# Moving a two-chunk SiLU branch from behind the attention of a layer into its fourth pair

### What does this kernel compute?

```python
for l in range(DEPTH_2):                       # 2 layers, 512 tokens, width 1024
    proj = h @ w_in[l]
    a_in, b_q, b_k, b_v, c_in, d_cq, d_ckv, d_kr = jnp.split(proj, SPLIT_POINTS, axis=-1)
    a = a_in[..., :GROUP_W] * jax.nn.sigmoid(a_in[..., GROUP_W:])
    a = depthwise_conv(a, conv_a_w[l], conv_a_b[l])
    o_a = jax.nn.silu(layer_norm(a, ln_a_g[l], ln_a_b[l]))       # 256 channels: the branch that is moved
    ...
    o_b = blocked_attention(q, k, v, HEAD_DIM ** -0.5).reshape(bsz, seq, GROUP_W)
    ...
    o_c = u * sv.reshape(bsz, seq, GROUP_W)
    ...
    o_d = blocked_attention(q_full[:, :, :, None, :], k_full, v_d,
                            (MLA_NOPE + MLA_ROPE) ** -0.5).reshape(bsz, seq, GROUP_W)
    mix = jnp.concatenate([o_a, o_b, o_c, o_d], axis=-1) @ w_out[l]
    h = layer_norm(DEEPNORM_ALPHA * h + mix, ln_mix_g[l], ln_mix_b[l])
```

### Which lines change?

ScalarE's Silu of the two chunks of o_a, the copies to their high parts and the table load back to logarithm and exponential move from behind the attention to its step for pair 3. The explicit early load of the Silu table at the last pair is taken out, so that the compiler places one ahead of the first Silu. VectorE's two subtractions for the low parts move from behind the attention to pairs 5 and 6. The output projection takes chunks 0 and 1 before 2 and 3. The arithmetic is the same, apart from the order in which the chunks are summed.

```diff
-                    order = (6, 7, 4, 5, 2, 3, 0, 1)
+                    order = (6, 7, 4, 5, 0, 1, 2, 3)
                     for k in order:
 ...
                         c = p - 3
                         dve.wait_ge(mix_low, 4 * l + c + 1)
                         st.tell(dve.tensor_tensor(OL[4 + c], U[:, c, :], as_f32(XH[:, 4 + c, :]), ALU.subtract), oc_done)
+                    if p in (5, 6):
+                        c = p - 5
+                        dve.wait_ge(mix_low, 4 * l + 2 + c + 1)
+                        st.tell(dve.tensor_tensor(OL[c], CV[:, c, :], as_f32(XH[:, c, :]), ALU.subtract), oa_done)
 
                 dve_pairs(dve, st, l_cfg, l, inside, lambda j: (OL[att_chunk[j]], as_f32(XH[:, att_chunk[j], :])))
-                for c in range(GC):
-                    dve.wait_ge(mix_low, 4 * l + 2 + c + 1)
-                    st.tell(dve.tensor_tensor(OL[c], CV[:, c, :], as_f32(XH[:, c, :]), ALU.subtract), oa_done)
 ...
                         act.wait_ge(mix_high, 2 * l + c + 1)
                         st.tell(act.activation(XH[:, 4 + c, :], U[:, c, :], ACT.Copy), mix_low)
-                    if p == len(l_pairs) - 1:
-                        act.preload_act_table_set("silu_and_others")
+                    if p == 3:
+                        for c in range(GC):
+                            act.wait_ge(ln_a["scaled"], GC * l + c + 1)
+                            st.do(act.activation(CV[:, c, :], CV[:, c, :], ACT.Silu, bias=col2(l, "la_b", c)))
+                            st.wait()
+                            st.tell(act.activation(XH[:, c, :], CV[:, c, :], ACT.Copy), mix_low)
+                        log_exp(act)
 
                 act_pairs(act, st, l_cfg, l, inside)
-                for c in range(GC):
-                    act.wait_ge(ln_a["scaled"], GC * l + c + 1)
-                    st.do(act.activation(CV[:, c, :], CV[:, c, :], ACT.Silu, bias=col2(l, "la_b", c)))
-                    st.wait()
-                    st.tell(act.activation(XH[:, c, :], CV[:, c, :], ACT.Copy), mix_low)
-                log_exp(act)
```

### What did one profiled run look like?

The page is one execution under the profiler, slowest core; times in us unless marked ns, Lnnn a source line. Parts: engine busy times, 40 slices in busy tenths (PEclk is TensorE's granted clock), DMA queues, the critical chain, the costliest instruction groups (busy, mean ns, idle before and its releaser), DMA issues.

```text
span 2211.2 us, 24796 instructions
## 1 busy us (share of the span) xinstructions
PE 2074.5 (94%) x10070; PEld 1450.8 (66%) x10070; DVE 1194.1 (54%) x1803; ACT 782.5 (35%) x1191; POOL 164.4 (7%) x120
## 2 busy tenths in 40 slices
PE   6999998999998899889998999999899989999997
PEld 5787787843333333358566888887685567888875
DVE  6455624423332233367775764656677847646565
ACT  4546534221111111154573421222445734212222
POOL 1000000000000000000200110102002001101020
PEclk9999999999999999999999999999999999999999
DMA  5342243479999999932201222233132012232321
GB/s 197 113 156 77 77 152 115 181 286 407 404 413 400 402 412 415 419 111 95 72 1 57 95 95 95 81 110 115 58 114 72 1 58 79 100 104 85 110 96 38
DMA packets 41138, 357.61 MB, mean 162 GB/s; under 512 B 6321, under 2 KB 7513, under 8 KB 13377
## 3 DMA queue, kind: packets, MB, share of 16 engines
q1 hardware_dynamic: 35872, 340.89, 40.6%
q0 software_dynamic: 4288, 10.95, 1.6%
q10 hardware_dynamic: 864, 4.19, 0.5%
HBM read 354.94 MB, written 6.83 MB: 164 GB/s over the span
## 4 chain that ended last, share of the span: by engine, by line
PE 79%; DMA 10%; DVE 6%; ACT 4%; issue 2%; SPq 0%; DVEq 0%; ACTq 0%
PE bank L1078 43%; PE bank L2007 10%; PE bank L443 7%; DMA ring<-in_expert_up_w 4%; PE bank L458 3%; DMA AUX<-in_expert_up_w 3%; PE bank L465 2%; PE bank L1799 2%; DMA H<-in_expert_up_w 2%; PE bank L1784 1%; PE bank L1815 1%; DVE split_weights L1285 1%; PE bank L2032 1%; PE bank L2100 1%; ACT S L1864 1%
## 5 line engine op out<-in xcount | busy, mean ns | idle before, releaser
L1078 PE MATMUL bank<-split_x_high,split_weights 128*128 128x512 f32 x2144 | 668.9, 392 | 22.8 <-DVE split_x_low L1299 14.7
L1078 PEld LDWEIGHTS bank<-split_x_high,split_weights 128*128 128x128 f32 x2144 | 405.5, 189 | 113.1 <-issue 28.7
L1293 ACT ACTIVATE split_weights<-ring 128x2048 fp32r<-128x2048 f32 (+2 forms) x117 | 218.8, 1870 | 554.1 <-PE bank L1078 519.4
L1285 DVE TENSOR_TENSOR split_weights<-ring,split_weights 128x2048 fp32r<-128x2048 f32 (+2 forms) x117 | 265.2, 2267 | 172.1 <-ACT split_weights L1293 172.0
L1078 PE MATMUL bank<-split_products,split_weights 128*128 128x512 f32 x1200 | 332.4, 393 | 4.5 <-DVE split_products L1475 4.5
L1078 PE MATMUL bank<-split_x_low,split_weights 128*128 128x512 f32 x800 | 313.0, 391 | 0.0
L1078 PEld LDWEIGHTS bank<-split_products,split_weights 128*128 128x128 f32 x1200 | 227.6, 190 | 53.8 <-DVE split_products L1475 6.0
L1078 PEld LDWEIGHTS bank<-split_x_low,split_weights 128*128 128x128 f32 x800 | 151.3, 189 | 31.6
L2007 PE MATMUL bank<-split_x_high,split_weights 128*128 128x512 f32 x512 | 163.4, 397 | 6.5 <-DVE split_x_low L2189 6.5
L1056 POOL TENSOR_TENSOR QKVG<-QKVG 128x512 f32<-128x512 f32 x44 | 97.8, 2223 | 791.4 <-DVE QKVG L1489 708.9
L670 DVE SCALAR_TENSOR_TENSOR S<-S,stats,bank 64x512 f32<-64x512 f32 x32 | 23.7, 740 | 222.6 <-ACT S L793 222.6
(11 more groups left out here) (435 smaller groups left out, 2963.9 us busy)
## 6 DMA issues: line engine op xcount, KB each, us to landing
ring<-in_ffn_w_up SPq DMA_DIRECT2D x44, 1024.0 KB, 4.9
ring<-in_w_in SPq DMA_DIRECT2D x24, 1024.0 KB, 4.8
QKVG<-in_expert_gate_w SPq DMA_DIRECT2D x11, 2048.0 KB, 24.4
AUX<-in_expert_up_w SPq DMA_DIRECT2D x11, 2048.0 KB, 29.3
QKVG<-in_expert_down_w SPq DMA_DIRECT2D x11, 2048.0 KB, 20.5
MKV<-in_expert_gate_w SPq DMA_DIRECT2D x11, 2048.0 KB, 25.0
ring<-in_expert_up_w SPq DMA_DIRECT2D x11, 2048.0 KB, 29.5
ring<-in_expert_down_w SPq DMA_DIRECT2D x11, 2048.0 KB, 20.1
```

The costliest lines, as they stand in the source:

```text
L1078: mm = pe.matmul(acc[:, :], w[:, u, k, m], x, start=first and q == 0, stop=last and q == 2)
L1285: st.tell(dve.tensor_tensor(w[:, 1, 0:ks, 0:nc_], raw_half(g)[:, :, 0:nc_], as_f32(w[:, 0, 0:ks, 0:nc_]), ALU.subtract), wl_done)
L1293: st.tell(act.activation(WHL[g % 2][:, 0, 0:ks, 0:nc_], raw_half(g)[:, :, 0:nc_], ACT.Copy), wh_done)
```

### What were the times without the change?

| | |
|---|---|
| time, median of 3 executions | 2217.62 us (2213.04 to 2220.71) |
| profiled execution: time, span | 2213.04 us, 2211.2 us |
| PE busy | 2074.5 us, 94% |
| DVE busy | 1194.1 us, 54% |
| ACT busy | 782.5 us, 35% |
| POOL busy | 164.4 us, 7% |
| share of the chain that ended last | PE 79%, DMA 10%, DVE 6%, ACT 4%, issue 2% |

### Did it help?

The edit cost 0.54% of the run time.

The changed kernel took 2230.80 us (median of 5 executions, 2229.18 to 2231.64), against 2217.62 us before: 13.2 us more, ratio 1.0054, 95% interval 1.0040 to 1.0068. The ratio is not the quotient of these two medians, which is 1.0059; three further executions of the changed kernel took 2226.27, 2226.93 and 2231.34 us. The forecast was slower by 8.4 us.

A forecast was written before the change was run, and what follows sets the result against it. The tight attention pipeline was taken as the bound: ScalarE's longer pair 3 stops TensorE. With VectorE's subtractions, 3.9 to 4.5 us per layer, 7.8 to 9.0 over two, taken as 8.4 on 2217.6: 2226.0 us, range 2220.5 to 2230.5.

The forecast's parts named there:

- Nothing to gain behind the attention: At the work's old place nobody waits for the subtractions, ScalarE's operations or table load; new chunk order buys nothing; gain about 0.
- the Silu table load at the last pair: End of attention: load said to run under TensorE's transposes; the next ScalarE copy waited 0.47 us for TensorE, not the table.
- The length of the insertion: ScalarE's step for pair 3: 3.95 us moved plus a Silu table load of 1.28 us, 5.23 us in all.
- The stop of TensorE: Value products behind pair 3's copies: after 1.00 us idle and 0.33 us slack, TensorE stops about 3.9 to 4.0 us.
- VectorE's subtractions at pairs 5 and 6: Two moved subtractions of 0.69 us may add up to 0.5 us more, pair 6 having one subtraction already.
- The failed step: Attention after the stop: cost per layer put at 3.9 to 4.5 us, from the stop and VectorE's subtractions only.
- The sum of 8.4 us: Both layers: 3.9 to 4.5 us each, 7.8 to 9.0 together, taken as 8.4 us on 2217.6; slower given 0.70.
- The forecast's other side: Later attention pairs give the stop back and the table load held the last pairs: 2215.0 us; faster given 0.04.
- the table load held the last pairs: Part of the other side: the load at the end of attention really delayed the last pairs, worth 1.28 us per layer.

### Why was the prediction right in direction and too small in size?

The main cause of the 13.2 us: SiLU work with two table loads, 5.3 us of ScalarE's time, was put into a tightly coupled attention pipeline. Once per layer TensorE stands still for 3.93 us, so that its value products come 4.0 us late, and after the stop it is granted half its clock, by which the lag grows by another 2.66 us in the first layer and 2.60 us in the second. That makes 6.68 and 6.60 us, 13.3 us in all.

- **Nothing to gain behind the attention: right.** The forecast said that nobody waited for the branch at its old place and that the new chunk order buys nothing. With the order changed alone the stage took 55.60 us as before, and the ratio was 0.9999 (0.9989 to 1.0008). In the changed kernel, with the work gone from there, the end of the attention and the part behind it are as long as before, within 0.3 us. One reading was off without harm: the Silu table load at the last pair, 1155.67 to 1156.95 us, ran beside TensorE's value products from 1155.71 us, and only its end beside the transposes that the forecast names.
- **The length of the insertion: right.** 5.23 us were forecast from the four operations and two table loads, 5.27 us were measured. The Trainium skill, page "ScalarE: Activation LUTs", section "What ACT_TABLE_LOAD costs", gives 1283 ns for a load; the trace agrees, 1283 ns for each. The same section adds about 1380 ns of drain to every switch. No such time stands here beside the load: ScalarE's copy before it ended at 1120.03 us, the load ran from 1120.04 us, the Silu started at 1121.34 us. The measurement decides.
- **The stop of TensorE: right.** Forecast: 1.00 us of ScalarE's idle time and 0.33 us of slack in front of TensorE are used up, the rest, 3.9 to 4.0 us, reaches TensorE and is never made up. Measured: a wait of 3.93 us, the value products 4.01 us later. With Identity in place of Silu and no table loads the same sum gives 1.35 us; measured were a wait of 1.08 us, value products 1.17 us late and a stage 1.30 us longer.
- **VectorE's subtractions at pairs 5 and 6, up to 0.5 us: right as a bound, little of it real.** Put back behind the attention they made the stage 0.1 us shorter. The kernels in which the full clock was kept (with filler matmuls, and without table loads) lose 0.13 us per layer at the place where they would act.
- **The failed step: TensorE was taken to go on at its old speed after the stop.** The sum of 8.4 us has no term for the clock, and no reason is given for leaving it out. The granted clock fell from 1.00 to 0.50 within the stop and stayed at 0.51 over the next 5.7 us; the value products of a pair took 1.98 us and not 1.09, its eight transposes 1.97 and not 1.09, the score matmuls of the next, which end after the clock's return, 2.84 and not 1.88. With TensorE kept busy by filler matmuls during the stop, the clock stayed at 1.00, the stage was 2.53 and 2.47 us shorter in the two layers, and the kernel took 2225.51 us, half a microsecond from the forecast of 2226.0 us (its executions spread over 8 us, so that this closeness is in part luck). The Trainium skill, page "TensorE: Matmul & The Clock Gate", Part 1, says that a clock gate lets half or all of the pulses of a 2.4 GHz clock through, by how busy the engine has been of late; the trace agrees on the two levels, 0.50 at the end of the stop and 1.00 before it and after the return.
- **The forecast's other side, a pipeline that gives the stop back, did not happen.** From the return of the full clock (lag 6.67 us) to the projection (lag 6.68 us) nothing was made up, though TensorE had short waits there, all for ScalarE. ScalarE was as late as TensorE: its exponentials of a later pair, at 1130.15 us before and 1141.99 us after, lie 6.67 us further from the scores of pair 2. Nor had the table load held the last pairs: with it gone from there, TensorE waited 1.36 and 0.74 us in them, as before.

The median of 2230.80 us lies just above the top of the range that was given, 2230.5 us. The missing term, 2 x 2.5 us, is the whole of the gap of 4.8 us between the forecast and the measured 13.2 us.

### What carries over to other kernels?

Work that an engine can do for free behind a stage is not free inside it: look for the slack between it and the engine that is to stay busy (here 1.33 us at that pair), and put in no more than that, table loads counted. Price a stop of TensorE as its length plus what comes at a lower clock afterwards; a single stop of 3.9 us cost 6.6 us here, one of 1.1 us cost about itself. If the SiLU must go inside the attention, it needs to come without a change of the table, since the load there and back (2.56 us) is more than the slack of 1.33 us however small the piece; the four operations alone would have to be spread over several pairs. Neither is tried here.

### What did the runs show of the hardware that was not expected?

- A single stop of 3.93 us between two stretches in which TensorE was fully busy took the granted clock to 0.50, in both layers of the changed kernel and in both of the kernel with the subtractions put back. One of 1.08 us and one of 0.49 us left it at 1.00, and so did one of 1.44 us (in front of the value products of pair 0) and one of 1.36 us, which every kernel has, the one before too.
- The half clock outlasted the stop: 0.51 over 5.7 us of back-to-back matmuls, and 1.00 after that.
- Transposes follow the clock as other matmuls do: eight of 128x128 in 1.09 us at 1.00, in 1.97 us at 0.50.
- Four matmuls whose result nobody reads for each layer, put where TensorE would have stood still, made the kernel with the moved SiLU 5.3 us faster by the medians, and 5.0 us by its two attention stages.
